# Down projections of the first two FFNs: one 512-wide product for a weight's high half and both halves of its activations

### What does this kernel compute?

```python
def conv_ffn(x, ln_g, up_w, conv_w, conv_b, down_w):
    u = causal_dwconv(rms_norm(x, ln_g) @ up_w, conv_w, conv_b)
    gate, up = u[..., :FFN_DIM], u[..., FFN_DIM:]          # FFN_DIM = 2816
    return (jax.nn.silu(gate) * up) @ down_w               # (256, 2816) @ (2816, 1024)

x = x + ff.astype(x.dtype)                                 # the residual behind it
```

### What does the change do?

In `dn0` and `dn1`, in the first three of four tile pairs, a k tile's three 256-wide matmuls become two: `wh` against high and low activations side by side, 512 columns wide into a whole PSUM bank, and `wl` against the high activations into its first 256 columns. The upper 256 columns of the bank are then added to `x` by a second VectorE instruction per output tile, with a wait between it and the first. The last pair, and all of `dn2`, stay as they are.

```diff
@@ stream (TensorE)
-                        if name == "dn2" and i < 3:
+                        if kind == PAIR3 and i < 3:
                             for k in ks:
                                 if i == 0 and t == 0:
                                     ready(k)
@@ residual3 (VectorE)
                             if scale is None:
+                                if p < 3:
+                                    step.add(V.tensor_tensor(x[:, m, :], bank(g)[:, T:2 * T], x[:, m, :], ALU.add))
+                                    step.wait()
                                 ins = V.tensor_tensor(x[:, m, :], bank(g)[:, 0:T], x[:, m, :], ALU.add)
                             else:
-                                if name == "dn2" and p < 3:
+                                if p < 3:
```

### Where does the old version spend its time?

How to read it: one execution, slowest core, us unless ns; L and a number is a source line. 1 busy time by engine, 2 the same in 40 slices (tenths; PEclk the granted TensorE clock), 3 DMA queues, 4 the chain that set the end, 5 groups by cost and what they waited for, 6 DMA issues and landing times.

```text
span 1147.8 us, 24061 instructions
## 1 busy us (share of the span) xinstructions
PE 1126.2 (98%) x9194; PEld 1094.9 (95%) x9194; DVE 922.3 (80%) x1608; ACT 699.3 (61%) x1011; POOL 183.9 (16%) x233
## 2 busy tenths in 40 slices
PE   7999999999999999999999999999999999999997
PEld 6999999999999999999999999999988999999987
DVE  5898887788888878877888877679997768888784
ACT  6767785566665457885766653465876347666531
POOL 1000241011112200000111122101224001333310
PEclk9999999999999999999999999999999999999999
DMA  7564456655557864334555578575443644555570
GB/s 264 179 240 164 174 172 231 238 190 183 182 174 265 300 228 153 132 116 144 198 183 183 174 252 298 187 255 188 148 162 120 212 172 170 181 180 185 181 276 37
DMA packets 43713, 220.22 MB, mean 192 GB/s; under 512 B 8063, under 2 KB 12656, under 8 KB 22640
## 3 DMA queue, kind: packets, MB, share of 16 engines
q1 hardware_dynamic: 31552, 185.25, 46.6%
q0 software_dynamic: 9264, 30.94, 7.5%
q10 hardware_dynamic: 2816, 2.90, 1.0%
HBM read 217.97 MB, written 1.11 MB: 191 GB/s over the span
## 4 chain that ended last, share of the span: by engine, by line
PE 83%; DVE 11%; ACT 3%; issue 1%; DMA 0%; ACTq 0%; DVEq 0%
PE ps L870 73%; DVE wl L567 3%; PE ps L959 3%; DVE work L2437 2%; ACT wh L553 1%; PE ps L963 1%; DVE work L2277 1%; PE ps L1500 1%; PE ps_idle L1139 1%; PE ps L1036 0%; PE ps L1341 0%; DVE small L2806 0%; DMA x<-in_x 0%; PE ps L1477 0%; DVE work L2255 0%
## 5 line engine op out<-in xcount | busy, mean ns | idle before, releaser
L870 PE MATMUL ps<-xh,wl 128*128 128x256 f32 x1776 | 508.8, 286 | 2.8 <-DVE xl L2272 1.1
L870 PE MATMUL ps<-xl,wh 128*128 128x256 f32 x1776 | 502.4, 283 | 0.0
L870 PE MATMUL ps<-xh,wh 128*128 128x256 f32 x1776 | 502.3, 283 | 0.0
L567 DVE TENSOR_TENSOR wl<-raw,wh 128x2048 fp32r<-128x2048 f32 (+1 forms) x175 | 394.5, 2255 | 69.2 <-ACT wh L553 68.4
L553 ACT ACTIVATE wh<-raw 128x2048 fp32r<-128x2048 f32 (+1 forms) x178 | 333.1, 1873 | 90.0 <-PE ps L870 72.5
L870 PEld LDWEIGHTS ps<-xh,wl 128*128 128x128 f32 x1776 | 340.3, 192 | 10.6 <-issue 8.8
L870 PEld LDWEIGHTS ps<-xl,wh 128*128 128x128 f32 x1776 | 340.6, 192 | 0.6 <-issue 0.5
L870 PEld LDWEIGHTS ps<-xh,wh 128*128 128x128 f32 x1776 | 340.5, 192 | 0.0
L870 PE MATMUL ps<-actr,wh 128*128 128x256 f32 x1624 | 293.0, 283 | 0.0
L870 PEld LDWEIGHTS ps<-actr,wh 128*128 128x128 f32 x1624 | 253.0, 192 | 0.0
L870 PE MATMUL ps<-actr,wl 128*128 128x256 f32 x812 | 231.1, 285 | 1.5 <-issue 1.0
(11 more groups left out here) (279 smaller groups left out, 1227.5 us busy)
## 6 DMA issues: line engine op xcount, KB each, us to landing
raw<-in_up SPq DMA_DIRECT2D x66, 1024.0 KB, 4.9
ada_w<-in_w_ada POOLq DMA_DIRECT2D x54, 256.0 KB, 5.3
raw<-in_xbc SPq DMA_DIRECT2D x12, 1024.0 KB, 5.2
work<-in_w_ada POOLq DMA_DIRECT2D x42, 256.0 KB, 5.2
raw<-in_z SPq DMA_DIRECT2D x8, 1024.0 KB, 4.9
raw<-in_so SPq DMA_DIRECT2D x8, 1024.0 KB, 4.9
raw<-in_dn0a SPq DMA_DIRECT2D x8, 1024.0 KB, 5.5
raw<-in_dn1a SPq DMA_DIRECT2D x8, 1024.0 KB, 5.2
```

The lines of the kernel that those rows point to most:

```text
L567: nc.vector.tensor_tensor(wl[:, b % RING, 0:n], raw[:, b % RING, 0:n], wh[:, b % RING, 0:n].bitcast(F32), ALU.subtract).then_inc(lo_done, 1)
L870: mm = nc.tensor.matmul(o, l, r, start=start and n == 0, stop=stop and n == 2)
```

### How long did it take before?

| what | value |
|---|---|
| time, median of 3 runs | 1149.63 us |
| profiled execution, its own time | 1149.51 us |
| its span in the profile | 1147.8 us |
| PE (TensorE matmul) busy | 1126.2 us, 98% |
| DVE (VectorE) busy | 922.3 us, 80% |
| ACT (ScalarE) busy | 699.3 us, 61% |
| chain that ended last | PE 83%, DVE 11%, ACT 3% |
| granted TensorE clock, 40 slices | 9 tenths or more in all |

### What was predicted before the run?

PE's matmul issue was taken to bound both stages: 1149.63 us less 0.88 in dn1 and 0.67 in dn0, nothing charged for the added adds, gave 1148.1 us, range 1147.2 to 1149.9.

### Faster or slower?

About level: a run takes 0.19% less time than it did.

| | before | changed kernel |
|---|---|---|
| median of 19 runs each | 1150.00 us | 1147.83 us |
| lowest to highest run | 1148.93 to 1152.67 | 1146.31 to 1150.95 |
| ratio, 95% interval | | 0.9981 (0.9975 to 0.9987) |
| profiled execution, own time | 1149.51 us | 1148.77 us |
| its span in the profile | 1147.8 us | 1146.9 us |

What follows compares the result with a forecast made beforehand.

Steps and rivals of the forecast that it cites:

- both forms push 768 columns: Down projections dn0 and dn1: only a third matmul's and weight load's cost beyond their columns is gained, 0.0067 us a k step.
- in dn1 all 132 k steps count: Second down projection: every converted k step shortens the kernel, 132 x 0.0067 = 0.88 us.
- the VectorE work at its end moves forward with PE: End of dn1: the chain from a slot PE frees to the residual add moves forward with PE.
- in dn0 only 100 k steps count: First down projection: 100 of its 132 converted k steps count, 100 x 0.0067 = 0.67 us.
- The 32 k steps on the first two weight slabs: Start of dn0: they run into the wait on wl at 355.12, which doesn't come sooner, so they don't count.
- the twelve added adds cost nothing: VectorE, dn0 and dn1: adds of 0.43 us, about 1 us per pair with a wait; wl is two slabs ahead, nothing charged.
- The rival of 1154 us: Added adds delay a wl, PE stalls 1 us in each of six pairs; slower by over 0.2% had chance 0.05.
- PE runs at full granted clock in both stages: dn0 and dn1: PE issues one matmul behind the other at full granted clock, its only wait 0.48 us in dn0.

### Why was the prediction right?

Forecast were 1148.1 us, 1.5 us less than before, with a chance of 0.83 for a change within 0.2%. Measured are 1147.83 us and a ratio of 0.9981 (0.9975 to 0.9987), so the median is inside the range of 1147.2 to 1149.9, and the middle of the interval is 0.19% faster, with its far end past the 0.2%. That the two times lie within 0.3 us of each other is in part luck: the forecast started from 1149.63 us, the median of 3 runs, 0.4 us below that of 19, and its gain of 1.5 us is 0.6 us below the measured 2.2.

The main cause, shown: PE, which bounds both stages (`dn0` and `dn1`, the first two down projections), issues a k step, one k tile's matmuls for one output tile, in 0.353 us instead of 0.360, since one matmul and one weight load of three are gone. With the 512-wide product split again into two 256-wide matmuls, into the same two bank halves, in the same order and with the same added adds, the kernel took the time of before (1.0001, 0.9992 to 1.0010), and both stages their old length to 0.01 us. In the third FFN's down projection, which had the wide form already, taking it away made the stage 0.95 us longer. Whether the matmul or its weight load costs the 0.007 us was not separated.

Point by point:

- That the gain is small because both forms push 768 columns: right. Merging two matmuls saves 0.007 us of 0.360, 2%, not a third. The third down projection, which had the wide form in the kernel before, ran 0.353 us a k step there too.
- That in dn1 all 132 k steps count, forecast 0.88 us: measured 0.94 (63.36 to 62.42 us). The term was sized by nine k steps read to 0.01 us, 0.0067 each; over 132 steps it is 0.0071. That the VectorE work at its end moves forward with PE was right: the first residual add came 0.10 us after the stage's end, before and after.
- That in dn0 only 100 k steps count, forecast 0.67 us: measured 0.76 (64.10 to 63.34 us). With dn1's 0.0071 a step 100 steps give 0.71; the other 0.05 us stays open. The 32 k steps on the first two weight slabs run into a wait on the low halves (wl) of the third, and that their gain is lost was right: the wait grew from 0.48 to 0.69 us, by the 0.21 us that 32 steps gained, and ended 12.17 us into the stage, where it had ended at 12.16.
- That the twelve added adds cost nothing: right. They took a pair's residual adds from 0.66 to 1.58 us on VectorE, 0.92 us more where about 1 was reckoned, but VectorE makes the wl two slabs ahead. Without the added adds (the product of wh with the low activations then stays out of x) both stages took the same 63.34 and 62.42 us. The rival of 1154 us, a stall of PE in each pair, did not come: no new wait on wl.
- That PE runs at full granted clock in both stages: right in every profile. Outside them the clock was not reckoned with, and there it did not always hold. In the profiled execution of the changed kernel the clock fell to the level of 1.2 GHz for some 3 us at 539 us, in untouched code, and took back 1.5 us of the 1.7; in a second profile of the same kernel it did not fall there, and the span was 1145.4 us. Of six further profiles, of variants and of the same kernel, two had such a drop at 136 to 144 us and one at 536 to 544 us. A part of the 4 us or so over which the runs of either kernel spread probably comes from this.

The stages account for 1.70 us, a ratio of 0.9985, inside the measured interval. Whether the median's further 0.5 us is real was not settled: the changed kernel timed once more came out 2.1 us faster (0.9983, 0.9974 to 0.9992), and 1.7 lies inside that interval too. One execution in which dn0 took 62.90 us shows a possible source, a quicker beat of the wide form; how often it occurs would need many profiles. A shift of waits in the third block, the other candidate, gave 0.56 us in the changed kernel's first profile and 0.05 in its second, and 0.38 and 0.23 us in two kernels without the gain.

### What carries over to other kernels?

In this kernel, where TensorE issues matmuls back to back, merging two that share their stationary operand saved 0.007 of 0.360 us a k step, not a third, as the merged one pushes the columns of both. Before such a change, read the two distances from the timeline over as many steps as there are, multiply by the count, and take off the part in front of a wait that something else ends. For a change this size compare the stage's first and last matmul in two profiles: that gave 0.76 and 0.94 us to a hundredth, where 11 timed runs with the change in one stage alone (0.9996, 0.9987 to 1.0005, for either) could not tell it from nothing.

### What did the runs show of the hardware?

- A matmul of 256 columns on these float32 halves starts 0.120 us after the one before it. A k step of a 512-wide and a 256-wide one takes 0.353 us, though its 768 columns are those of three narrow ones (0.360 us). So the matmul that was merged away was worth 7 ns. The Trainium skill ("TensorE: Matmul & The Clock Gate", "Wait — 56ns, not 53.3ns?") gives a fixed 2.5 ns per matmul beyond its columns for a stream of bf16 matmuls at full clock. Carried over to the 132 k steps of a stage, that would be 0.3 us as an estimate; the 0.94 us of dn1 disagree, and the measurement decides.
- The wide form has two beats, 0.3533 and 0.3467 us a k step, in identical code at full granted clock. The slower one ruled in every profiled stage with the wide form but one: there dn0 ran mostly at the quicker one from 360 to 388 us and was 0.44 us shorter. What picks the beat was not tried.
- A short idle stretch of PE (0.51 us, near 537 us) was followed by a drop of the granted clock to half for some 3 us in some executions and not in others, at a price of 1.5 us; like drops at 136 to 144 us made two other executions reach the changed stages 0.7 and 1.1 us later than the kernel before.
